# Attention heads in pairs on TensorE: S products side by side, V products in alternation

## The edit

PE's program alone changes. It goes by pairs of items. Pair step p does S of items 2p and 2p+1, then the turns of items 2p-2 and 2p-1, then V of items 2p-4 and 2p-3, where the products of the two heads alternate by key tile. All instructions, their operands and the programs of the other engines stay the same.

```diff
-                for n_ in range(N + 3):
-                    if n_ < N:
-                        qt, h = items[n_]
-                        keys = CTX_LEN if qt < 2 else TOK
-                        hp = slice(64 * (h % 2), 64 * (h % 2) + 64)
-                        if n_ >= 4:
-                            pe.wait_ge(e["aE"].sem, e["aE"][n_ - 4])
-                        mm(bank[n_ % 4][:, 0:keys], T[hp, T_NQ + h // 2, P * qt:P * qt + P], T[hp, T_NK + h // 2, 0:keys],
-                           start=True, stop=True).then_inc(e["aS"].next(n_), 1)
-                    if 2 <= n_ <= N + 1:
-                        m_ = n_ - 2
-                        qt, h = items[m_]
+                head_rows = lambda h: slice(64 * (h % 2), 64 * (h % 2) + 64)
+                for p_ in range(N // 2 + 2):
+                    if p_ < N // 2:
+                        for n_ in (2 * p_, 2 * p_ + 1):
+                            qt, h = items[n_]
+                            keys = CTX_LEN if qt < 2 else TOK
+                            hp = head_rows(h)
+                            if n_ >= 4:
+                                pe.wait_ge(e["aE"].sem, e["aE"][n_ - 4])
+                            mm(bank[n_ % 4][:, 0:keys], T[hp, T_NQ + h // 2, P * qt:P * qt + P], T[hp, T_NK + h // 2, 0:keys],
+                               start=True, stop=True).then_inc(e["aS"].next(n_), 1)
+                    if 1 <= p_ <= N // 2:
+                        for m_ in (2 * p_ - 2, 2 * p_ - 1):
+                            qt, h = items[m_]
+                            pe.wait_ge(e["aP"].sem, e["aP"][m_])
+                            if m_ >= 2:
+                                pe.wait_ge(e["aC"].sem, e["aC"][m_ - 2])
+                            for i in range(2 if qt < 2 else 4):
+                                last = tp(bank[4 + m_ % 2][:, P * i:P * i + P], T[:, T_E[m_ % 4], P * i:P * i + P])
+                            last.then_inc(e["aT"].next(m_), 1)
+                    if p_ >= 2:
+                        m0 = 2 * p_ - 4
+                        qt = items[m0][0]
                         nk = 2 if qt < 2 else 4
-                        pe.wait_ge(e["aP"].sem, e["aP"][m_])
-                        if m_ >= 2:
-                            pe.wait_ge(e["aC"].sem, e["aC"][m_ - 2])
+                        pe.wait_ge(e["aC"].sem, e["aC"][m0 + 1])
+                        if m0 >= 4:
+                            pe.wait_ge(e["aD"].sem, e["aD"][m0 // 2 - 2])
                         for i in range(nk):
-                            last = tp(bank[4 + m_ % 2][:, P * i:P * i + P], T[:, T_E[m_ % 4], P * i:P * i + P])
-                        last.then_inc(e["aT"].next(m_), 1)
-                    if n_ >= 3:
-                        m_ = n_ - 3
-                        qt, h = items[m_]
-                        nk = 2 if qt < 2 else 4
-                        pe.wait_ge(e["aC"].sem, e["aC"][m_])
-                        if m_ >= 4 and m_ % 2 == 0:
-                            pe.wait_ge(e["aD"].sem, e["aD"][m_ // 2 - 2])
-                        hp = slice(64 * (h % 2), 64 * (h % 2) + 64)
-                        for i in range(nk):
-                            last = mm(bank[6 + m_ // 2 % 2][hp, 0:P], T[:, T_VTOK + i, 64 * h:64 * h + 64],
-                                      T[:, T_PT + m_ % 2, P * i:P * i + P], start=(i == 0), stop=(i == nk - 1))
-                        last.then_inc(e["aO"].next(m_), 1)
+                            for m_ in (m0, m0 + 1):
+                                h = items[m_][1]
+                                last = mm(bank[6 + m_ // 2 % 2][head_rows(h), 0:P], T[:, T_VTOK + i, 64 * h:64 * h + 64],
+                                          T[:, T_PT + m_ % 2, P * i:P * i + P], start=(i == 0), stop=(i == nk - 1))
+                                if i == nk - 1:
+                                    last.then_inc(e["aO"].next(m_), 1)
```

## What the kernel has to compute

```python
def context_attention(q, k, v):            # layer 0 only: context queries, 256 context keys
    logits = jnp.einsum('bqhd,bkhd->bhqk', q, k).astype(jnp.float32) * d ** -0.5
    p = jax.nn.softmax(logits, axis=-1).astype(v.dtype)
    return jnp.einsum('bhqk,bkhd->bqhd', p, v).reshape(b, n, h * d)
...
# neighbourhood_attention, both layers: latent queries, window keys with a bias and all context keys
    logits = jnp.concatenate([s_win.reshape(s_win.shape[:5] + (n_win,)), s_ctx], axis=-1)
    p = jax.nn.softmax(logits, axis=-1).astype(v.dtype)
...
    o = (jnp.einsum('brnqhd,brnwkhd->brnqhd', p_win, vg)
         + jnp.einsum('bhrnqc,bchd->brnqhd', p_ctx, v_ctx))
```

## Where the time went without the edit

| what | value |
|---|---|
| time, median of 3 (lowest, highest) | 2430.43 us (2426.06, 2434.13) |
| profiled execution: time, span | 2431.27 us, 2429.5 us |
| PE, DVE, ACT busy in the span | 2095.9 us, 1358.3 us, 1119.5 us |
| mean granted PE clock of the span | 0.912 of full speed |
| layer 0, turns before the attention, 430 to 441 us: PE busy, granted clock | 8.38 of 11 us, 0.94 |
| layer 0, 256 keys and the first 512-key items, 441 to 490 us: PE, DVE busy, granted clock | 49.00 and 21.09 of 49 us, 0.51 |
| layer 0, 512 keys, 490 to 527 us: PE, DVE busy, granted clock | 36.45 and 25.41 of 37 us, 0.96 |
| layer 1, 512 keys, 1700 to 1720 us and 1720 to 1741 us: granted clock | 0.89, 1.00 |
| DVE, one item of 256 keys, first to last of its instructions (446.34 to 447.41 us) | 1.07 us |

### Profiler output for the unedited kernel

How to read it: one execution, slowest core, us unless ns; L and a number is a source line. 1 busy time by engine, 2 the same in 40 slices (tenths; PEclk the granted TensorE clock), 3 DMA queues, 4 the chain that set the end, 5 groups by cost and what they waited for, 6 DMA issues and landing times.

```text
span 2429.5 us, 34316 instructions
## 1 busy us (share of the span) xinstructions
PE 2095.9 (86%) x13849; PEld 1656.9 (68%) x13849; DVE 1358.3 (56%) x1931; ACT 1119.5 (46%) x1402; POOL 347.8 (14%) x372
## 2 busy tenths in 40 slices
PE   4699988999888999979999759967888898799995
PEld 3478633568776777567777548854688797677774
DVE  5732154364456555468888552264544564688884
ACT  3632144431144444437777542155321554477772
POOL 3020600012310000011111130330113000012110
PEclk9999899588999999969999969888988899799997
DMA  9945212000014664439999936322000274499994
GB/s 291 298 98 103 53 52 70 1 1 2 2 37 148 163 156 156 139 121 373 372 384 390 329 112 121 79 69 70 1 2 2 60 176 148 177 378 393 392 392 169
DMA packets 248383, 393.56 MB, mean 162 GB/s; under 512 B 8062, under 2 KB 131220, under 8 KB 248128
## 3 DMA queue, kind: packets, MB, share of 16 engines
q1 hardware_dynamic: 232512, 339.76, 43.9%
q0 software_dynamic: 14720, 48.78, 5.8%
q10 hardware_dynamic: 1024, 3.22, 0.4%
HBM read 370.63 MB, written 21.10 MB: 161 GB/s over the span
## 4 chain that ended last, share of the span: by engine, by line
PE 61%; DMA 13%; DVE 10%; ACT 7%; issue 5%; POOL 2%; DVEq 0%; ACTq 0%; SPq 0%; POOLq 0%
PE bank L772 30%; DMA W<-in_moe_w_gate_dram 9%; PE bank L756 3%; DVE W_R L2058 3%; PE bank L1197 2%; PE bank L921 2%; PE bank L1010 2%; PE bank L942 2%; PE bank L1199 2%; PE bank L1198 2%; PE bank L1015 2%; PE bank L994 2%; DMA W<-in_w_ada_dram 1%; PE bank L830 1%; PE bank L855 1%
## 5 line engine op out<-in xcount | busy, mean ns | idle before, releaser
L772 PE MATMUL bank<-T_R 128*128 128x512 f32 (+1 forms) x1792 | 525.5, 360 | 52.0 <-DVE T_R L1718 28.1
L2058 DVE TENSOR_TENSOR W_R<-W,T_R 128x2048 fp32r<-128x2048 f32 x192 | 430.5, 2286 | 13.8 <-ACT T_R L1576 13.3
L1576 ACT ACTIVATE T_R<-W 128x2048 fp32r<-128x2048 f32 x192 | 367.2, 1918 | 135.7 <-DMA W<-in_moe_w_gate_dram 62.1
L772 PEld LDWEIGHTS bank<-T_R 128*128 128x128 f32 x1792 | 333.4, 195 | 104.7 <-issue 36.0
L772 PE MATMUL bank<-T_R,W_R 128*128 128x512 f32 (+1 forms) x1088 | 385.7, 354 | 0.0
L772 PEld LDWEIGHTS bank<-T_R,W_R 128*128 128x128 f32 x1088 | 211.8, 195 | 25.5
L756 PE MATMUL bank<-C,T 128*128 128x128 f32 (+2 forms) x779 | 131.0, 308 | 111.5 <-DVE T L2193 32.3
L1725 DVE TENSOR_TENSOR W_R<-W,T_R 128x1024 fp32r<-128x1024 f32 x136 | 163.0, 1221 | 111.3 <-ACT T_R L1517 110.3
L1197 PE MATMUL bank<-T_R 128*128 128x512 f32 x512 | 206.1, 403 | 20.5 <-DVE W_R L2058 20.5
L756 PEld LDWEIGHTS bank<-C,T 128*128 128x128 f32 (+2 forms) x779 | 98.6, 159 | 170.2 <-issue 38.2
L1687 DVE TENSOR_TENSOR W_R<-W,T_R 128x2048 fp32r<-128x2048 f32 x48 | 109.6, 2288 | 165.1 <-ACT T_R L1340 164.9
(11 more groups left out here) (270 smaller groups left out, 3425.1 us busy)
## 6 DMA issues: line engine op xcount, KB each, us to landing
W<-in_w_in_dram SPq DMA_DIRECT2D x64, 1024.0 KB, 10.5
W<-in_moe_w_gate_dram SPq DMA_DIRECT2D x64, 1024.0 KB, 8.8
W<-in_moe_w_up_dram SPq DMA_DIRECT2D x64, 1024.0 KB, 8.5
W<-in_moe_w_down_dram SPq DMA_DIRECT2D x64, 1024.0 KB, 7.9
W<-in_w_ada_dram SPq DMA_DIRECT2D x48, 1024.0 KB, 10.1
y_rows<-T POOLq DMA_DIRECT2D x32, 512.0 KB, 6.4
W<-in_w_out_dram SPq DMA_DIRECT2D x8, 1024.0 KB, 5.8
W<-in_w_branch_na_dram SPq DMA_DIRECT2D x4, 1024.0 KB, 4.9
```

The costliest lines, as they stand in the source:

```text
L772: last = mm(bank[b][:, TOK - w_:TOK], a_, r_, start=(k == 0), stop=(k == n - 1))
L1576: sc.activation(flat(hi_exp(C_, q)), flat(w_view(C_, 4)), ACT.Copy).then_inc(s_hi, 1)
L2058: ve.tensor_tensor(flat(lo_view(C_, 4)), flat(w_view(C_, 4)), flat(hi_exp(C_, q)), ALU.subtract).then_inc(s_lo, 1)
```

## Forecast, written ahead of the run

The prediction took PE to bound both attention stages. 256-key pairs saving 11 us and 512-key pairs losing 9 to 26 gave -2 to +15 us; leaning to the low clock, plus a little for V, it forecast 2441 us, range 2424 to 2457.

## On the chip

Run time stayed within half a per cent, up by 0.35%.

| | before | after |
|---|---|---|
| median time (lowest, highest), 20 runs each | 2430.57 us (2425.89, 2449.24) | 2438.39 us (2430.74, 2452.68) |
| profiled execution: time, span | 2431.27 us, 2429.5 us | 2439.1 us, 2437.4 us |
| PE busy in the span, mean granted clock | 2095.9 us, 0.912 | 2064.7 us, 0.907 |

The ratio is 1.0035 with a 95% interval of 1.002 to 1.0049: the change makes the kernel slower by about 8 us, although PE is busy for 31 us less.

A forecast was written before the change was run, and what follows sets the result against it.

The forecast's parts named there:

- the knot: Attention, new order: DVE's copy waits for V behind turns that wait for DVE's division, making a pair step one chain.
- both stages were bound by PE: Both attention stages before: PE's waits run S, turns, V without a gap; 512-key pair 5.32 us, 256-key pair 5.64.
- Two heads overlap on PE: Paired products in attention: an S pair takes 1.05 us, and alternating V products about 1.0.
- The knot makes a 512-key pair 5.95 us: 512-key attention pairs at full clock: DVE 4.25, turns 0.6, V pair 1.0, given as 5.95 us against 5.32.
- 256-key pairs fall from 5.64 to 4.2 us and save 11 us: Attention with 256 keys: a pair takes 4.2 us against 5.64; eight pairs give back 11 us.
- 512-key pairs lose 9 us at the full clock and 26 at the low one: Sixteen 512-key attention pairs: about 9 us lost at full clock, 26 if it stays at 1.2 GHz, held somewhat likelier.
- The two bounds: Sixteen 512-key attention pairs: loss of about 9 us at full clock, or 26 at 1.2 GHz (117 against about 91).
- the sum: Whole kernel: 256-key pairs give back 11 us, 512-key pairs lose 9 to 26, so from -2 to +15 us.
- the clock term: 512-key attention pairs: less busy PE may be held at 1.2 GHz, a loss of 26 us instead of about 9.
- The rival: Attention: full clock throughout, 256-key pairs about 3.4 us, saving 18; kernel 2420 us; faster by over 0.3% held at 0.13.

## Afterwards

### Why the prediction was right

The change took 31 us of work from PE, and the kernel became 8 us slower, 2438.39 against 2430.57 us. The main cause that the lighter PE gained nothing is the order in which engines wait for each other: DVE's wait for V made a 512-key pair 5.80 us long in place of 5.32. DVE copies the output of two heads, and that copy waits for their V products. In the new order these V products stand in PE's queue behind the turns of the newest pair, and those wait for the division that DVE does right before the copy. DVE's two items, the turns and the V pair thus follow one another, and only the S pair runs beside them; this chain is the knot of the points below. With V moved ahead of the turns and nothing else changed in the programs, a pair took 4.07 us and the kernel 2396.11 us, 42 us less; with PE's program untouched and only DVE's copy one item later it took 2415.63 us, 23 us less. In the two profiles the attention as a whole is 2.5 us longer than before. The other 5.4 us of their difference lie outside it, and their cause is open.

Point by point:

- Before, both stages were bound by PE. This held: PE is busy for 93 to 98% of the attention's three stretches before, for 66 to 81% after.
- Two heads overlap on PE. This was read from three S products in 1.98 us and assumed for V. Both held: an S pair takes 1.13 us and a V pair 1.09 us. The Trainium skill, "TensorE: Matmul & The Clock Gate", Part 3 on packing small matmuls, says that matmuls in distinct row groups or column groups run concurrently; the trace agrees, with rows 0 to 63 and 64 to 127 for S and output partitions 0 to 63 and 64 to 127 for V.
- The knot makes a 512-key pair 5.95 us. Measured 5.80: the step held. Its terms (4.25 on DVE, 0.6 for the turns, 1.0 for V) add up to 5.85, not 5.95, and a DVE item was taken as 1.94 us where in this chain the next follows after 1.85.
- 256-key pairs fall from 5.64 to 4.2 us and save 11 us. Measured 4.12 us and 9.9 us.
- 512-key pairs lose 9 us at the full clock and 26 at the low one, the low one being likelier. Measured 12.4 us for both layers (5.2 + 7.2). The clock did neither: granted 0.79 and 0.78 in the two stretches, with rounds of 5.80 us and rounds of 6.67 us mixed. No round of either layer's chain took the 7.3 us of a pair wholly at 1.2 GHz; the longest took 6.68. This term was mis-sized: it was put towards the upper bound, and what it measured lies near the lower one. The two bounds also start from different times before: 9 goes with 16 x 5.32 = 85 us, 26 with 91 us, for which no row was given. That the clock falls because PE has less to do is not shown either: with V ahead of the turns PE did the same work, and layer 0's attention was granted 0.90.
- What the sum did not have: 5.4 us of the difference of the two profiles lie outside the attention, 4.6 of them in the stretch to the end of layer 0's DeltaNet stage, where the granted clock was 0.84 and 0.83 in the two middle quarters against 0.88 and 0.92 before. This stage took 162.2 us before and 165.9 after; it took 165.9 with V ahead of the turns, 163.6 with the copy later, 161.7 with the V products issued head by head and 165.9 with turns put between the two S products of a pair, so it varies by 4 us among kernels with no tie to their order or their speed. That the change causes it is not shown. The predicted 2441 us came close to 2438.39 partly because this stood in for the clock term that turned out smaller.
- The rival, a clock full throughout with 256-key pairs of 3.4 us and a kernel at 2420 us, didn't come: the clock was 0.57 in the 256-key stretch.

That the clock was the cause by itself (less PE work, lower clock, more time) is refuted by the two kernels named above, with V ahead of the turns and with DVE's copy one item later: PE had the same work there, the time fell, and layer 0's attention was granted 0.90 and 0.81 against 0.72. The clock adds to the knot, and it rose when the knot was gone, so the 42 us hold a part that came by the clock; how large it is was not separated. In the kernel after, each 512-key round with V at the low clock costs 0.87 us more, since V is on the chain.

The Trainium skill, "TensorEngine Tiling (Array Packing)", section PSUM Bottleneck, warns that after a fourfold speedup of TensorE by tiling, copying out of PSUM may become the bottleneck. The trace agrees in part: with V ahead of the turns a 512-key pair takes 4.07 us, and PE stands idle for 0.89 us ahead of V until ACT has copied the turned pieces out of PSUM. But DVE is nearly full as well (two items of about 1.85 us and an output copy of 0.29), and most of that is softmax and not copying.

### What to carry to other kernels

When work is grouped on one in-order engine, walk one round of every other engine and ask what each wait now stands behind: here a copy of old results was tied to the turns of new ones, and a PE with 31 us less to do gave a slower kernel. The cure here was to issue the products whose inputs are oldest first, ahead of anything that waits for the freshest result; that one move was worth 42 us. A wait that sits early in the consumer's loop can be moved as well, without touching the producer, and is a cheap test of such a theory.

### What the runs showed of the hardware

- Products in different column halves overlap even when they are not issued in alternation: two heads' V products, 256 keys, took 1.13 us one head after the other and 1.12 us in alternation, where one head alone took 1.05 us before; with 512 keys 1.58 and 1.09 us, where one head alone took 1.02 to 1.09.
- Weight loads run beside matmuls although the V weights fill all 128 rows: in the timeline of the kernel after, 16 loads took 0.85 us (480.37 on) within the 1.09 us of their products. The Trainium skill, "TensorE: Matmul & The Clock Gate", Part 3, "The mechanism", says in one place that loads overlap matmuls in flight only in another row group, and in another that a load is also pulled ahead when it goes to the background weight buffer; the trace goes against the first as a general rule and is in line with the second.
- PE's busy share did not order the granted clock: layer 0's attention had 0.72 with PE busy for 97% of it (before), 0.90 with 76% (V ahead of the turns), and 0.60 with 89% (turns put between the two S products of a pair). Its 256-key stretch before had 0.55 with PE busy for 96% of it.
